# Five input layers of the third block as 2 by 2 block products in Strassen's form

## The edit

Five of the seven layers become pairs of seven products. The new first stage is a SevenStage of qk3 (first pair plain) and cc (no plain pair, the same input sums), with the norm ahead of it as before and rope as a lane from its 16th step. The second stage is dense, with v3 and cx and the retention as a lane from the sixth unit; the retention waits for the last eviction of v3. The third is a SevenStage of gconv (first pair plain), gret and cb, with the head norm as its lane. In it silu is applied by ScalarE to an evicted pair, VectorE multiplies the gated pair into the convolution or the retention two pairs later, and the place that a pair is written to must have been read by its gate (`place_free`). The weights of the layers are loaded in the new order. The arithmetic of rope, retention, convolution and head norm stays.

```diff
+        self.gate, self.late, self.hands_on, self.place_free = None, None, False, lambda engine, p: None
...
+    def gate_with(self, gate, late=None):
+        self.gate, self.late = gate, late
+        if late:
+            late.hands_on = True
+    def gated(self, dve, p):
+        if p < 0 and self.late:
+            self.late.gated(dve, self.late.count + p)
+        elif p >= 0:
+            self.after(dve, "rows", p + 1)
+            self.gate(dve, p)
...
             self.product_done(act, p, 4)
+            self.place_free(act, p)
...
             if self.post and self.by == "dve" and p:
                 self.finish(dve, p - 1)
+            if self.gate or self.late and p < 2:
+                self.gated(dve, p - 2)
+            self.place_free(dve, p)
             yield
             self.product_done(dve, p, 6)
             self.after(dve, "copied", nth)
...
+        if self.gate and not self.hands_on:
+            for p in range(self.count - 2, self.count):
+                self.gated(dve, p)
...
-    for name in ("qk3", "v3", "cc", "cx", "gconv", "cb", "gret"):
+    for name in ("qk3", "cc", "v3", "cx", "gconv", "gret", "cb"):
...
-    DenseStage(core, [("qk3", units_of(of_h, SEQ, copy_to(core, qk))),
-                      ("v3", tokens_of_h(lambda eng, ps, t, c0: nc.vector.tensor_copy(v[:, t, c0:c0 + ps.shape[1]], ps), "dve"))],
-               banks=range(5), before=[norms], lanes=[(1, [FirstNorm(norms, lambda k: core.col("final2", k))])]).run()
+    two = lambda t, p: t[:, 2 * p:2 * p + 2, :]
+    in_halves = lambda t: lambda k, a, b: t[:, 4 * k:4 * k + 4, a:b]
...
-    def silu_after(n):
-        def read(eng, ps, ch, t0, t1):
-            nc.scalar.wait_ge(conv_done.sem, conv_done.at(n(ch)))
-            return nc.scalar.activation(u[:, ch, :], ps, ACT.Silu)
-        return read
-    def gate_conv(dve, k, t0, t1):
-        nc.vector.tensor_tensor(conv[:, k, :], conv[:, k, :], u[:, k, :], ALU.mult).then_inc(conv_done.sem, conv_done.add(1))
-    def times_conv(eng, ps, k, t0, t1):
-        nc.vector.wait_ge(conv_done.sem, conv_done.at(3 * KC + k + 1))
-        return nc.vector.tensor_tensor(conv[:, k, :], ps, conv[:, k, :], ALU.mult)
-    def gate_retention(dve, k, t0, t1):
-        dve.wait_ge(normed.s["chunk"].sem, normed.s["chunk"].at(k + 1))
-        nc.vector.tensor_tensor(R[:, k, :], R[:, k, :], u[:, k, :], ALU.mult)
     times_u = lambda eng, ps, ch, t0, t1: nc.vector.tensor_tensor(u[:, ch, :], ps, u[:, ch, :], ALU.mult)
-    rotated = Rope(core, 0, qk, KC, SEQ, core.c("common", "rot32"), cos, sin, (6, 7), core.work[:, 0:512])
-    kept = Retention(core, rotated, qk[:, 0:4], qk[:, 4:8], v, R)
-    normed = HeadNorm(core, 1, R, KC, SEQ, S2, core.slab[5][:, 0:SEQ], core.c("common", "ones")[:, 0:32], core.c("common", "pick4"), 1, P, 1e-6,
-                      lambda k: core.col("gn", k), R, (3, 4, 5, 6), core.small[:, 0:32], first=kept.all_taken)
-    DenseStage(core, [("cc", units_of(of_h, SEQ, copy_to(core, u))),
-                      ("cx", units_of(of_h, SEQ, times_u, "dve", ("dve", convolve))),
-                      ("gconv", units_of(of_h, SEQ, silu_after(lambda ch: 3 * (ch + 1)), "act", ("dve", gate_conv))),
-                      ("cb", units_of(of_h, SEQ, times_conv, "dve")),
-                      ("gret", units_of(of_h, SEQ, silu_after(lambda ch: 3 * KC + ch + 1), "act", ("dve", gate_retention)))],
-               banks=(0, 1, 2), lanes=[(0, [rotated, kept, normed])]).run()
-    two = lambda t, p: t[:, 2 * p:2 * p + 2, :]
+    rotated = Rope(core, 2, qk, KC, SEQ, core.c("common", "rot32"), cos, sin, (6, 7), core.work[:, 0:512])
+    kept = Retention(core, lambda pe: made.wait_evicted(pe, "v3", 7), qk[:, 0:4], qk[:, 4:8], v, R)
+    normed_h = norms.s["chunk"]
+    scratch = Carve(flat[5])
+    qk3 = SevenProducts(core, "qk3", in_halves(H), SEQ, flat[4], scratch, lambda p: two(qk, p), ready=lambda dve: dve.wait_ge(normed_h.sem, normed_h.at(KC)))
+    cc = SevenProducts(core, "cc", in_halves(H), SEQ, flat[4], scratch, lambda p: two(u, p), plain=False, sums_of=qk3)
+    rotated.first = lambda pe, c: qk3.pair_done(pe, c // 2)
+    SevenStage(core, [qk3, cc], banks=range(5), before=[norms],
+               lanes=[(1, [FirstNorm(norms, lambda k: core.col("final2", k))]), (16, [rotated])]).run()
+    made = DenseStage(core, [("v3", tokens_of_h(lambda eng, ps, t, c0: nc.vector.tensor_copy(v[:, t, c0:c0 + ps.shape[1]], ps), "dve")),
+                      ("cx", units_of(of_h, SEQ, times_u, "dve", ("dve", convolve)))], banks=(0, 1, 2), lanes=[(6, [kept])])
+    made.run()
+    normed = HeadNorm(core, 1, R, KC, SEQ, S2, flat[5][:, 0:SEQ], core.c("common", "ones")[:, 0:32], core.c("common", "pick4"), 1, P, 1e-6,
+                      lambda k: core.col("gn", k), R, (3, 4, 5, 6), core.small[:, 0:32])
+    gated = core.side[5]["step"]
+    scratch = Carve(flat[5][:, SEQ:])
+    def silu(act, p):
+        return nc.scalar.activation(two(u, p), two(u, p), ACT.Silu)
+    def gate_conv(dve, p):
+        nc.vector.tensor_tensor(two(conv, p), two(conv, p), two(u, p), ALU.mult).then_inc(gated.sem, gated.add(1))
+    def gate_retention(dve, p):
+        dve.wait_ge(normed.s["chunk"].sem, normed.s["chunk"].at(2 * p + 2))
+        nc.vector.tensor_tensor(two(R, p), two(R, p), two(u, p), ALU.mult).then_inc(gated.sem, gated.add(1))
+    def times_conv(dve, p):
+        dve.wait_ge(gated.sem, gated.at(p + 1))
+        return nc.vector.tensor_tensor(two(conv, p), two(conv, p), two(u, p), ALU.mult)
+    own = lambda p: two(u, p)
+    gconv = SevenProducts(core, "gconv", in_halves(H), SEQ, flat[3], scratch, own, silu)
+    gret = SevenProducts(core, "gret", in_halves(H), SEQ, flat[3], scratch, own, silu, plain=False, sums_of=gconv)
+    cb = SevenProducts(core, "cb", in_halves(H), SEQ, flat[3], Carve(flat[5][:, SEQ:]), own, times_conv, "dve", plain=False, sums_of=gconv)
+    gconv.gate_with(gate_conv)
+    gret.gate_with(gate_retention, gconv)
+    cb.gate_with(None, gret)
+    for i, part in enumerate((gret, cb)):
+        part.place_free = lambda engine, p, i=i: engine.wait_ge(gated.sem, gated.at(4 * i + p + 1))
+    SevenStage(core, [gconv, gret, cb], banks=(0, 1, 2, 7), lanes=[(2, [normed])]).run()
...
-        self.core, self.rotated, self.q, self.k, self.v, self.R = core, rotated, q, k, v, R
+    def __init__(self, core, values_ready, q, k, v, R):
+        self.core, self.values_ready, self.q, self.k, self.v, self.R = core, values_ready, q, k, v, R
         c = lambda name: core.c("third", name)
...
-        turned = self.rotated.s["step"]
-        pe.wait_ge(turned.sem, turned.at(2 * KC))
...
             pe.wait_ge(r["scores_read"].sem, r["scores_read"].at(n + 1))
+            if n == 0:
+                self.values_ready(pe)
```

More of the change, by code:

```diff
@@ L3587, in third_block @@
                      core.small[:, 32:48])
-    DenseStage(core, [("qk3", units_of(of_h, SEQ, copy_to(core, qk))),
-                      ("v3", tokens_of_h(lambda eng, ps, t, c0: nc.vector.tensor_copy(v[:, t, c0:c0 + ps.shape[1]], ps), "dve"))],
-               banks=range(5), before=[norms], lanes=[(1, [FirstNorm(norms, lambda k: core.col("final2", k))])]).run()
+    two = lambda t, p: t[:, 2 * p:2 * p + 2, :]
+    in_halves = lambda t: lambda k, a, b: t[:, 4 * k:4 * k + 4, a:b]
+    flat = [t[:, :] for t in core.slab]
     u, conv = S6, spare
@@ L3640, in added @@
                     post=lambda k: nc.vector.tensor_tensor(x[:, k, :], x[:, k, :], y[:, k, :], ALU.add))
-    flat = [t[:, :] for t in core.slab]
     SevenStage(core, [SevenProducts(core, "wo3", lambda k, a, b: (R, conv)[k][:, :, a:b], SEQ, core.slabs[:, 5 * core.slab_cols:], Carve(flat[1]),
@@ L3652, in third_block @@
     turn = Rope(core, 4, kr, 1, SEQ, core.c("common", "rot32"), cos, sin, (7,), core.work[:, 0:512])
-    in_halves = lambda t: lambda k, a, b: t[:, 4 * k:4 * k + 4, a:b]
     normed_h = core.side[1]["chunk"]
@@ L3726 @@
 class Retention(Side):
-    def __init__(self, core, rotated, q, k, v, R):
-        self.core, self.rotated, self.q, self.k, self.v, self.R = core, rotated, q, k, v, R
+    def __init__(self, core, values_ready, q, k, v, R):
+        self.core, self.values_ready, self.q, self.k, self.v, self.R = core, values_ready, q, k, v, R
         c = lambda name: core.c("third", name)
```

## What the kernel has to compute

```python
EVEN_SPLITS = (512, 512, 1024, 1024, 1024, 1024, 1024, 1024)

def even_layer(h, positions, w_in, conv_w, conv_b, gn, w_out):
    b, s, _ = h.shape
    q, k, v, g_ret, cb, cc, cx, g_conv = split_cols(h @ w_in, EVEN_SPLITS)
    q = rope(q.reshape(b, s, 8, 64), positions)
    k = rope(k.reshape(b, s, 8, 64), positions) * (64 ** -0.5)
    v = v.reshape(b, s, 8, 128)
    r = retention(q, k, v)
    r = rms_norm_3(r, gn.reshape(8, 128)).reshape(b, s, 1024)
    y_conv = cb * short_conv(cc * cx, conv_w, conv_b)
    mix = jnp.concatenate([r * jax.nn.silu(g_ret), y_conv * jax.nn.silu(g_conv)], axis=-1)
    return mix @ w_out
```

## Baseline

| what | value |
|---|---|
| median of three executions (lowest, highest) | 3815.68 us (3811.79, 3819.06) |
| the profiled execution: its own time, its span | 3815.85 us, 3813.8 us |
| TensorE matmul busy over the span | 3530.0 us, 93% |
| VectorE, ScalarE busy over the span | 1150.5 us (30%), 661.7 us (17%) |
| stage qk3 and v3, 2939 to 3052: TensorE, VectorE, ScalarE busy | 111.95, 15.31, 4.69 of 113.00 us |
| stage cc to gret, 3052 to 3377: TensorE, VectorE, ScalarE busy | 321.25, 72.75, 27.99 of 325.00 us |
| granted TensorE clock in these two stretches | 0.99, 1.00 |

### Its profile

The page is one execution under the profiler, slowest core; times in us unless marked ns, Lnnn a source line. Parts: engine busy times, 40 slices in busy tenths (PEclk is TensorE's granted clock), DMA queues, the critical chain, the costliest instruction groups (busy, mean ns, idle before and its releaser), DMA issues. The chain is left out here.

```text
span 3813.8 us, 54765 instructions
## 1 busy us (share of the span) xinstructions
PE 3530.0 (93%) x24260; PEld 2224.1 (58%) x24260; DVE 1150.5 (30%) x2488; ACT 661.7 (17%) x1457; POOL 77.5 (2%) x128
## 2 busy tenths in 40 slices
PE   7999999798988889889788899999999999999997
PEld 4444678433332333257676787888887444467756
DVE  1211455310111101134676213235523032124344
ACT  2011540200000000012343105112100001001232
POOL 0000000000000000000222000000000000000000
PEclk9999999999999999999999999999999999999999
DMA  5333101799999999940000210222221111121110
GB/s 232 117 132 110 45 24 48 297 428 428 427 428 425 422 427 425 428 190 1 4 4 4 106 41 16 78 81 89 89 88 67 66 67 67 66 71 51 53 61 23
DMA packets 125834, 593.63 MB, mean 156 GB/s; under 512 B 7296, under 2 KB 37632, under 8 KB 99232
## 3 DMA queue, kind: packets, MB, share of 16 engines
q1 hardware_dynamic: 125600, 590.14, 38.9%
HBM read 588.02 MB, written 2.10 MB: 155 GB/s over the span
## 5 line engine op out<-in xcount | busy, mean ns | idle before, releaser
L393 PE MATMUL banks<-slabs,ring 128*128 128x264 f32 (+3 forms) x3144 | 1022.6, 484 | 6.4 <-PEq L323 3.5
L393 PEld LDWEIGHTS banks<-slabs,ring 128*128 128x128 f32 (+1 forms) x3144 | 592.6, 191 | 396.5 <-issue 335.6
L1891 PE MATMUL banks<-ring,slabs 128*64 128x512 f32 x2304 | 518.3, 598 | 83.8 <-DMA ring<-in_w_exp 71.9
L2536 PE MATMUL banks<-slabs,ring 128*128 128x256 f32 (+1 forms) x2072 | 457.8, 382 | 0.0
L2536 PEld LDWEIGHTS banks<-slabs,ring 128*128 128x128 f32 x2072 | 393.0, 190 | 61.0 <-issue 2.3
L1891 PEld LDWEIGHTS banks<-ring,slabs 128*64 128x64 f32 x2304 | 163.3, 137 | 414.5 <-issue 319.1
L1891 PE MATMUL banks<-slabs 128*64 128x512 f32 x768 | 171.9, 596 | 21.5 <-DMA slabs<-in_w_exp 18.6
L2734 PE MATMUL banks<-slabs,ring 128*128 128x264 f32 x768 | 172.4, 386 | 1.6 <-issue 1.6
L2028 DVE TENSOR_TENSOR rstd<-work,banks 128x512 f32<-128x512 f32 x32 | 22.0, 688 | 486.6 <-PE banks L1891 486.6
L2734 PEld LDWEIGHTS banks<-slabs,ring 128*128 128x128 f32 x768 | 145.8, 190 | 26.8 <-issue 1.9
L393 PE MATMUL banks<-ring,slabs 128*128 128x512 f32 (+3 forms) x560 | 158.3, 439 | 0.0
(11 more groups left out here) (529 smaller groups left out, 3581.5 us busy)
## 6 DMA issues: line engine op xcount, KB each, us to landing
ring<-in_w_exp SPq DMA_DIRECT2D x144, 2048.0 KB, 15.8
slabs<-in_w_exp SPq DMA_DIRECT2D x48, 2048.0 KB, 31.9
ring<-in_w_in SPq DMA_DIRECT2D x19, 2048.0 KB, 10.8
ring<-in_w_ff SPq DMA_DIRECT2D x16, 2048.0 KB, 8.3
ring<-in_even_w_in SPq DMA_DIRECT2D x14, 2048.0 KB, 7.9
ring<-in_w_ada SPq DMA_DIRECT2D x12, 2048.0 KB, 8.4
ring<-in_w_out SPq DMA_DIRECT2D x4, 2048.0 KB, 7.8
ring<-in_even_w_out SPq DMA_DIRECT2D x4, 2048.0 KB, 9.4
```

Source lines behind the costliest of these rows:

```text
L393: mm = core.nc.tensor.matmul(to, lhsT, rhs, start=kk0 + k < g, stop=kk0 + k >= kcs - g)
L1891: ins = mm(out[64 * c:64 * c + CAP, :], lhsT[:, k, :], w[:, at:at + 512], start=first and k == 0, stop=last and k == 3)
L2536: last = mm(self.bank[p, which], a[:, k, :], b[:, k, :], start=k == 0, stop=k == h - 1)
```

## On the chip

New time over old: 0.9968, so close to no change.

With the change the kernel takes 3803.43 us (median of 7 executions, 3794.98 to 3806.50); the kernel before takes 3815.68 us in the same series. The ratio is 0.9968, with a 95% interval of 0.9959 to 0.9977. The kernel is faster by about 12 us, where 21.7 were forecast, and the time lies 0.4 us above the forecast range. The profiled execution took 3803.43 us itself, over a span of 3801.7 us.

What follows compares the result with a forecast made beforehand. TensorE was taken to bound both changed stages and set the end. Of about 30 us saved in 18 pairs about 9 come back, leaving 21; predicted 3794 us, between 3786 and 3803, faster by over 0.2% with 0.94.

Steps and rivals of the forecast that it cites:

- The gross saving: In 18 pairs of the five layers, seven products for eight free 1.7 us of TensorE each, about 30 us.
- The cost of VectorE's chain: Beside rope VectorE needs 14 us a pair against TensorE's 12.1; two such pairs cost 2 to 4 us.
- the other side: VectorE's weight differences, with rope, head norm and gates, hold TensorE over 2 us in all 18 pairs; about 3825 us; slower: 0.02.
- the idle time of zero in the 2072 seven-product records: In the kernel before, existing seven-product matmuls had no idle time, so they never wait for VectorE.
- The boundaries: One stage boundary more, behind cx, waits for an eviction and three convolution steps; about 4 us in all.
- The retention's wait for the last values (v3): In the second stage, waiting for the last values costs about 1 us.
- the ends of the two seven-product stages: At the ends of the first and third stages, 1 us more is lost.

Runs made afterwards that it cites:

- the kernel with both edits: Changed kernel plus the head norm's scaling one step later on VectorE and the last chunk's convolution at the third stage's start; 3790.58 us, 0.9932 of the kernel before.

## Review

### Why the prediction was right in direction and wrong in size

The main cause of the measured outcome: taking one of eight products out of each of 18 pairs of 256 columns frees about 30 us of TensorE, which bounds these layers, and about half of that is lost again, 7.1 us of it to one step's misalignment between two engines in the head norm. Making an eighth product again on TensorE alone lengthened the changed stretch by 31.7 us and made the kernel slower than before (1.0039); one empty step more on VectorE, which sets the misalignment right and leaves all the work as it was, shortened the third stage (gconv, gret and cb, with the head norm) by 7.1 us and brought the kernel from 0.9968 to 0.9942 of the kernel before.

- **The gross saving was right.** The prediction took 1.7 us a pair from the trace of the kernel before, 30 us in all. By the starts of the records in the traces a pair of 256 columns takes 13.74 us dense and 12.08 us in seven products; 18 x 1.66 is 29.9 us.
- **The cost of VectorE's chain was put in the wrong place, and its mechanism was wrong.** The prediction added up VectorE's work in a pair, found 14 us beside rope against 12.1 us of TensorE, and put 2 to 4 us there. Rope cost nothing: VectorE was busy for 23.42 of the 28 us with rope in them, and TensorE for all 28.00. The 12.1 us left out rope's own four products on TensorE, with which a pair takes 15.52 us, more than the 14 us of VectorE. A rope step also takes its input from TensorE in the same step in which TensorE makes it, so VectorE hardly waits, and each weight difference was ready when its product came. The head norm, with less work (VectorE busy 18.00 of 37 us), cost 7.1 us, in four stalls of 1.53 us and their restarts: its scaling asks for a product of TensorE one step before TensorE makes it, and holds up the weight difference behind it. The prediction had no term for the head norm; it named it only in the way to the other side. It took from the idle time of zero in the 2072 seven-product records of the kernel before that such products do not wait for VectorE, and did not compare the two engines' step counts in the lanes. That is the step that failed most; that a cost of VectorE's chain stood in the sum at all was luck, as rope, for which it was reckoned, had none.
- **In the kernel before the same misalignment was free.** There VectorE also waited for the products that lay out the factors (L860), 5.2 to 6.4 us at a time, as ahead of this scaling (start, length, line, idle time before):

```profile
3260.56 0.75 DVE L913 SCALAR_TENSOR_TENSOR slabs<-slabs,param,banks 128x512 f32<-128x512 f32 x1 [6.41 <-PE banks L860]
3261.23 0.68 DVE L3611 TENSOR_TENSOR ring<-ring,slabs 128x512 f32<-128x512 f32 x1
```

But a dense product waits for nothing that VectorE makes except an emptied bank, with three banks in turn, and in that stage no idle time of TensorE was ended by VectorE. The seven-product form put weight differences, needed within one or two products, into the same queue. The Trainium skill, "TensorE: Matmul & The Clock Gate", section "Architectural detail: the array is 16× 32×32, not 1× 128×128", says that VectorE's queue is strictly first in, first out; the trace agrees, with 2.67 us of idle time on VectorE while a difference whose inputs were ready stood behind the scaling: it started 5.21 us behind the start of the product whose weights it replaces, and 1.93 us behind it with the scaling one step later.

- **The boundaries were about right.** Forecast were 4 us for the new boundary between two stages and 1 us for the ends of the two seven-product stages; idle time of TensorE at the boundaries rose from 2.7 us (two of them) to 6.4 (three), by 3.7 us. The retention's wait for the last values (v3) was forecast at 1 us and took 0.87 us.
- **The clock was not in the sum.** Behind the boundary ahead of the third stage, with 3.49 us of idle time, the granted clock fell, and 48 records took 12.29 us instead of 10.60, 1.7 us more. With the convolution of the last chunk moved behind that boundary the idle time was 1.34 us and the clock did not fall. It fell in all three profiles with 3.49 or 3.50 us there (12.29, 12.29 and 13.58 us) and in neither of the two with 1.34 us. At the start of the output layer wo3, behind 2.04 us of idle time, it fell in two of the five profiles with the change, so that boundary costs 1.7 us in some executions and nothing in others.
- **The sum.** 29.9 saved; 3.7 for boundaries, 0.9 for the values, 7.1 for the head norm, 1.7 and 1.7 for the clock behind two boundaries make 15.1 given back, where 9 were forecast, and leave 14.8. The profile shows 15.6 for the changed stretch. The rest, 0.8 us, is near what a better clock gave at its start, where 16 spreading matmuls of the norm took 2.53 us instead of 3.78. Another 3.5 us were lost in the profile in code that the change does not touch, with a lower clock in parts of it (0.96 instead of 0.98 from 1600 to 2000 us, down to 0.50 instead of 1.00 at two groups of products behind the changed stretch). Such stretches differ by about as much from one execution to another of these kernels, and it is not shown that the change has any part in it. Without them the time would have been near 3800 us, among the times that were forecast (3786 to 3803), with the same step wrong.
- **The other side, slower at 3825 us,** would have needed VectorE to hold TensorE for over 2 us in each of the 18 pairs. There were four stalls of 1.53 us in all.

With the scaling one step later and the last chunk's convolution behind the boundary the kernel took 3790.58 us, 0.9932 of the kernel before, a saving of 26 us (3818.45 x 0.0068): the forecast of 21.7 lay within what the change can give, and above what it gives as written.

### What to carry to other kernels

When work that was woven beside products with no inputs from VectorE is woven beside products that need a difference from VectorE every other product, compare lane by lane in which step each engine gives and in which the other takes: a wait that was free becomes a stall, and one empty step is the mend. Busy time does not show it (23.42 of 28 us cost nothing, 18.00 of 37 us cost 7.1); what shows it is VectorE idle ahead of an operation with a needed one behind it. And keep the tail of a stage short: what VectorE does behind the last product is idle time of TensorE at the barrier, and here, at 3.5 us, the clock fell as well.

### What the runs showed of the hardware

- At the starts of the third stage and of wo3 the granted clock of TensorE fell to its lower level behind idle times of 3.49 and 3.50 us in all three profiles that had them, behind 1.34 us in neither of two, and behind 2.04 us in two of five. A short idle time is not safe by that alone: at the norm ahead of qk3, which has idle times of 1.88 and 1.06 us with short groups of products between them, the clock fell in five of the six profiles (0.50 from 2936 to 2940 us in the kernel before; 1.00 there in the kernel with both edits). The Trainium skill, "TensorE: Matmul & The Clock Gate", section "What's actually happening", says that the window in which the activity of the engine is watched runs freely and does not start anew with the kernel; that the same 2.04 us went either way in these profiles agrees with it.
- Two stretches of unchanged code differ by 3.5 and 3.6 us among six executions, with mean granted clocks from 0.979 to 0.984. A gain of 4 us is read from the stretch in the trace, and not from one time.
